# A recurrent layer's input projection: eight of its twelve plain chunks written as seven half products

## The chip, the cores and the metric

One core of a Trainium2 chip runs the whole program in one launch. The metric is the device time of one execution in microseconds, as the median of several runs. The core has a matrix engine (TensorE, PE in the rows; its weight loads are PEld), three elementwise engines (VectorE or DVE, ScalarE or ACT, GpSimd or POOL), and DMA queues, of which the one of the sync engine (SP) carries the weights.

## The reference

A two-part network on 256 tokens of width 1024, all in fp32. First a block with gated linear attention, latent attention and a mixture of 64 experts; then two layers. Each of these has a feed-forward block, a mixer with attention over a memory of 256 rows, and a second feed-forward block, each followed by a layer norm. The mixer of the first layer is a short convolution, that of the second a recurrent cell (mLSTM). The recurrent mixer, cut to what the change touches:

```python
u = x @ w_in_mlstm                                 # 1024 x (4*768 + 8 + 256)
qk, v, o_pre, gates = split(u[:, :-256])           # 1536, 768, 768, 8 columns
qk = silu(causal_dwconv(qk, qk_conv_w))            # 4 taps, per column
q, k = split(qk, 2)                                # 4 heads of 192
h = mlstm_chunkwise(q, k, v, log_i, log_f)
h = (h - mean) * rsqrt(var + eps) * head_norm_g
tok = sigmoid(o_pre) * h
xa = memory_cross_attention(u[:, -256:], mem_kv)   # 4 heads of 64
x = layer_norm(alpha * x + concat(tok, xa) @ w_out)
```

## The kernel before

The weights stream through a ring of eight 1 MB chunks (`ring`, `load(i, ...)`): chunk i is loaded once chunk i-8 has been counted in the semaphore `spent`. A chunk of an input projection is 1024 rows by 256 columns. In the recurrent layer (`lstm`, one function for each engine) there are thirteen of them from `AT_LSTM` on: number 0 holds the memory attention's queries, 1 to 6 the 1536 query and key columns that are convolved, 7 to 9 the values, 10 to 12 the output gate.

**TensorE's order** (line 1736 on): the gates and chunks 0 and 1 by halves of the tokens, in between the transposes of the normalised second token tile, then `group` (L1607) for chunk 2, `scores` (L1626), `group` for 3 and 4, `turn_p` (transposes of the attention weights, L1634), `group` for 5 and 6, `attend` (L1644), eight products that spread the rows of the gates over partitions (L1766) and four small transposes. Then `token_group` (L1779), with operands exchanged so that tokens lie on partitions, for chunks 7, 8 and 9; the score products of the recurrent cell (L1802, L1806), which wait for all six activations (`silu`), for `xy_out` and for the eight exponentials (`wt`); `token_group` for 10; the products with the values (L1816); 11 and 12; and the output projection (L1650). A plain group has 32 instructions with 256 moving columns. PSUM has eight banks; the groups go through banks 0 to 3 in turn and wait there for `pad`, `col` and `va`, which count banks that have been read out.

**VectorE's order** (line 2278 on): `rows(4)` (scale and shift of the residual, L2011, L2012), the copy of the queries (L2195), some small fills, the gates' biases, and the semaphore `na` with L2288. Then `padded(g)` for g = 0 to 5: a copy of a chunk out of PSUM into `pad` (L2293) and, for each of its two column tiles, one scaling (L2297) and three multiply-adds (L2299) of the causal convolution. After `padded(0)` come five operations on four partitions (L2318 to L2323, two of them scans) that end in `em_in`, and then `highest` (the maximum of the attention scores, L2199); after `padded(1)` comes `shares` (L2205). At the end `values(n)` (L2312) copies the values, split where a head of 192 ends.

**ScalarE's order** (L1937 on): loads of the next norm's rows, the exponential and the logarithm of the gates, which waits for `na`; the exponential of `em`, which waits for `em_in`; eight exponentials of the scores (L1909), `p_out` (L1914), six activations (L1948), eight exponentials into `wt` (L1953), and the sigmoids of the output gate (L1957).

**GpSimd** has nothing in this layer before `wt`. It works in the convolution layer (lines 2406 to 2416): for each of eight chunks it makes four sums of blocks of 128 columns by 512 rows, in two buffers, after the normalised tiles are counted in `zn`. There `split` (L1697) does a chunk in seven half products of 4 by 128 rows and 128 tokens (56 instructions), from the chunk, the tokens, the four weight sums and four token sums (`token_sums`, L2124 to L2128). ScalarE's `keep` copies the first product out of its bank (L1922), and VectorE's `post` (L2224 to L2233) adds the seven into the four quarters of the result, each addition reading one operand from PSUM. The two sets of banks (2, 3 and 0, 1) alternate.

Of the kernel before, what the change touches and what calls it, by code (L numbers as in the profile page):

```python
# [1382 lines left out]
CU = {2: (0, 0), 1: (0, P), 4: (0, 2 * P), 3: (1, 0), 5: (1, P), 7: (1, 2 * P), 6: (1, 3 * P)}  # L1383
PLAIN, SPLIT = 2, 8
DB = {1: 0, 2: 1, 6: 2, 5: 3, 3: 4, 7: 5, 4: 6}
# [13 lines left out]
def whole(K, M, E, N, X, Y, out):  # L1399
# [36 lines left out]
    def extra(n):  # L1436
        return SPLIT if n else 0

# [6 lines left out]
    with nc.Block() as block:  # L1445
# [43 lines left out]
        def _(pe):  # L1489
# [20 lines left out]
            def ffn(n, j):  # L1510
# [31 lines left out]
                def mixed(c):  # L1542
                    pe.wait_ge(s["sum"], FPOS * n + 2 * c + 2)
                    for p in (3, 5, 7, 6, 4):
                        if c == 0 and p == 5:
                            pe.wait_ge(s["tx"], n + 1 + (n > 0))
                        product(c, p)
# [187 lines left out]
            def lstm():  # L1735
                at = AT_LSTM
                def gates(t):
                    for k in range(KD):
                        for f2 in range(2):
                            pe.matmul(ps[32 * f2:32 * f2 + HH, 0, t * P:(t + 1) * P], X.wgate[:, k, f2 * HH:(f2 + 1) * HH],  # L1740
                                      N.xT[:, k, t * P:(t + 1) * P], start=(k == 0), stop=(k == KD - 1))

                pe.wait_ge(ls["gates"], 16)
                first_tile(4)
                gates(0)
                tile_group(at, 1, 0)
                turn(4, 1)
                tile_group(at + 1, 2, 0)
                both_tiles(4)
                gates(1)  # L1750
                tile_group(at, 1, 1).then_inc(s["spent"], 1)
                tile_group(at + 1, 2, 1).then_inc(s["spent"], 1)
# [29 lines left out]

                pe.wait_ge(ls["pad"], 3)
                token_group(at + 7, 0)
                pe.wait_ge(ls["col"], 1)
                pe.wait_ge(ls["pad"], 4)
                token_group(at + 8, 1)
                pe.wait_ge(ls["pad"], 5)
                token_group(at + 9, 2)

# [17 lines left out]
                mm.then_inc(ls["sc_mm"], 1)  # L1808
                pe.wait_ge(ls["pad"], 6)
                token_group(at + 10, 3)  # L1810
                pe.wait_ge(ls["pt"], 4)
                for t in range(TT):
# [4 lines left out]
                mm.then_inc(ls["num_mm"], 1)  # L1817
                pe.wait_ge(ls["va"], 1)
                token_group(at + 11, 0)
                pe.wait_ge(ls["va"], 2)  # L1820
                token_group(at + 12, 1)
                pe.wait_ge(ls["va"], 3)
                pe.wait_ge(ls["hv"], 1)
# [24 lines left out]
        def _(a):  # L1848
            def load_rows(j):
                a.wait_ge(s["rows"], TT * j)  # L1850
                a.dma_start(N.b[:, :], rowb(j).partition_broadcast(P)).then_inc(moe.ld_rows, 16)
                a.dma_start(N.g[:, :], rowg(j).partition_broadcast(P)).then_inc(moe.ld_rows, 16)
# [84 lines left out]
            def lstm():  # L1937
                load_rows(5)
# [7 lines left out]
                for g in range(6):  # L1946
                    a.wait_ge(ls["conv"], g + 1)
                    a.activation(X.cv[:, 2 * g:2 * g + 2, :], X.cv[:, 2 * g:2 * g + 2, :], ACT.Silu).then_inc(ls["silu"], 1)  # L1948
                a.wait_ge(ls["bc_mm"], 1)
# [24 lines left out]
        def _(v):  # L1974
# [302 lines left out]
            def lstm():  # L2277
                at = AT_LSTM
                rows(4)
                queries(1, 1, at)  # L2280
                v.memset(X.va[:, :, :, HD:HD + 1], 1.0)
                for hh in range(HH):
# [6 lines left out]
                                       op1=ALU.min).then_inc(ls["na"], 1)  # L2289

                def padded(g):
                    v.wait_ge(s["spent"], at + 2 + g)
                    v.tensor_copy(X.pad[:, 2 * g:2 * g + 2, QE:QE + S], ps[:, (2 + g) % 4, :].rearrange("p (j t) -> p j t", j=2))\  # L2293
                     .then_inc(ls["pad"], 1)
                    v.wait_ge(ls["pad"], g + 1)
                    for m in (2 * g, 2 * g + 1):
                        c(v.tensor_scalar(X.cv[:, m, :], X.pad[:, m, QE:QE + S], qw(m, QE), None, ALU.mult))  # L2297
                        for q in range(QE):
                            i = v.scalar_tensor_tensor(out=X.cv[:, m, :], in0=X.pad[:, m, q:q + S], scalar=qw(m, q),  # L2299
                                                       in1=X.cv[:, m, :], op0=ALU.mult, op1=ALU.add)  # L2300
                            if m % 2 == 0 or q < QE - 1:
                                c(i)
                    i.then_inc(ls["conv"], 1)

                def values(n):
                    v.wait_ge(s["spent"], at + 8 + n)
                    for t in range(TT):
                        lo = n * FC
                        while lo < (n + 1) * FC:
                            hh, off = divmod(lo, HD)  # L2310
                            m = min(HD - off, (n + 1) * FC - lo)
                            i = v.tensor_copy(X.va[:, t, hh, off:off + m], ps[:, n, t * FC + lo - n * FC:t * FC + lo - n * FC + m])  # L2312
                            lo += m
                    i.then_inc(ls["va"], 1)

                padded(0)
                v.wait_ge(ls["lf"], 1)
# [85 lines left out]
        def _(g):  # L2403
            front.gpsimd(g)
            for n in range(8):
# [3 lines left out]
                wait_chunk(g, AT_CONV + PLAIN + n)  # L2409
                o, w = csum(n), w8(AT_CONV + PLAIN + n)  # L2410
                a11, a12, a21, a22 = w[:, 0:4, 0:P], w[:, 4:8, 0:P], w[:, 0:4, P:FC], w[:, 4:8, P:FC]
                first = K.pc.mark(g.tensor_tensor(o[:, 0], a21, a22, ALU.add))
# [23 lines left out]
def f(*shape):  # L2436
    return (shape, F32)


def network(nc, dram, out):  # L2440
    K = Kit()
    K.nc, K.dram = nc, dram
    with ExitStack() as ctx:
# [93 lines left out]
        place(nc, X, "x_", T[4], end, xp=f(P, TT * XH, NM), xpT=f(P, TT * XH, 2, P), pad=f(P, 12, S + QW - 1), cv=f(P, 12, S),  # L2537
              rowsel=f(HH, HH, P), wt=f(P, TT, HH, S), va=f(P, TT, HH, HD + 1))
        N.xT, N.b, N.act, N.hT, N.cb, N.us, N.xs, N.ud, N.sums, N.hs, N.p1, N.pd = X.xT, X.b, X.act, X.hT, X.cb, X.us, X.xs, X.ud, X.sums, X.hs, X.p1, X.pd
# [36 lines left out]
```

## Time and profile before

| | us |
|---|---|
| median of 3 runs | 2152.82 (2152.62 to 2153.84) |
| the profiled execution's own time | 2151.94 |
| its span | 2150.2 |
| TensorE busy | 1796.4 (84%) |
| VectorE busy | 887.2 (41%) |
| ScalarE busy | 217.2 (10%) |
| GpSimd busy | 63.2 (3%) |

Times in the rows are microseconds from the start of the span. The page cuts the span into 40 slices of 53.75 us; the recurrent mixer lies in slices 34 to 36. A time line names start, duration, engine, line, operation, output and inputs, shapes, count, and in brackets the engine's idle time before it. The chain of waits is followed back from the last instruction, and names what the end waited for at each moment.

### The profile page before, as it was taken

How to read it: one execution, taken by the hardware profiler on the slowest of the kernel's cores; microseconds unless marked ns; L12 is line 12 of the kernel's file. 1: busy time of each engine (PE TensorE's matmuls, PEld its weight loads, DVE VectorE, ACT ScalarE, POOL GpSimd, SP SyncE). 2: the span in 40 equal slices, each digit the busy share in tenths (PEclk: the TensorE clock that was granted, in tenths of full speed). 3: DMA queues.
4: the chain of work that ended last, by engine and by line, in shares of the span. 5: the costliest groups of instructions: out<-in, count | busy, mean ns of one | idle time of the engine just before them, and what ended most of it. 6: DMA issues, size and time to landing. Idle time of an engine off the chain costs nothing.

```text
span 2150.2 us, 26800 instructions
## 1 busy us (share of the span) xinstructions
PE 1796.4 (84%) x11688; PEld 1199.5 (56%) x11688; DVE 887.2 (41%) x1866; ACT 217.2 (10%) x415; POOL 63.2 (3%) x76
## 2 busy tenths in 40 slices
PE   9997666655665565556699999999999999999998
PEld 7753233222222221222299759799679957869973
DVE  3341111011011111110186756676777676447675
ACT  2520000000000000000110011100010002201000
POOL 1100000000000000000000006000000000000000
PEclk9998888788888877787899999999999999999999
DMA  9389999999999999999976444464545554425640
GB/s 278 113 338 421 423 428 425 428 428 427 428 426 428 428 427 428 428 427 427 395 234 208 175 161 141 155 206 167 178 156 186 187 176 157 137 82 179 206 175 25
DMA packets 187507, 604.42 MB, mean 281 GB/s; under 512 B 15025, under 2 KB 139371, under 8 KB 162299
## 3 DMA queue, kind: packets, MB, share of 16 engines
q1 hardware_dynamic: 181760, 595.25, 71.6%
q10 hardware_dynamic: 5627, 7.42, 1.0%
q8 instruction: 94, 1.54, 0.3%
q14 instruction: 26, 0.21, 0.0%
HBM read 601.60 MB, written 1.05 MB: 280 GB/s over the span
## 4 chain that ended last, share of the span: by engine, by line
PE 66%; DMA 31%; DVE 2%; SPq 1%; ACT 0%; issue 0%; DVEq 0%
PE banks L1524 26%; DMA e_W<-in_expert_w_gate 12%; PE banks L1555 12%; DMA e_W<-in_expert_w_down 10%; DMA e_W<-in_expert_w_up 9%; PE banks L1062 7%; PE banks L216 3%; PE banks L1074 3%; PE banks L1650 2%; PE banks L1779 2%; PE banks L1697 2%; PE banks L1607 2%; PE banks L1616 1%; PE banks L1044 1%; PE banks L428 1%; PE banks L435 1%
## 5 line engine op out<-in xcount | busy, mean ns | idle before, releaser
L1062 PE MATMUL banks<-e_W,e_xT 128*32 128x512 f32 x2048 | 283.4, 715 | 167.6 <-DMA e_W<-in_expert_w_gate 87.2
L1062 PEld LDWEIGHTS banks<-e_W,e_xT 128*32 128x32 f32 x2048 | 70.5, 129 | 367.7 <-issue 188.9
L1074 PE MATMUL banks<-e_W,e_hT 128*32 128x512 f32 x960 | 137.0, 735 | 134.6 <-DMA e_W<-in_expert_w_down 134.6
L1524 PE MATMUL banks<-x_xs,x_sums 128*128 128x128 f32 x2112 | 243.0, 275 | 0.0
L1524 PEld LDWEIGHTS banks<-x_xs,x_sums 128*128 128x128 f32 x2112 | 239.4, 192 | 0.0
L1524 PE MATMUL banks<-x_xT,x_ring 128*128 128x128 f32 x1408 | 164.4, 275 | 0.0
L1293 DVE TENSOR_TENSOR c_h<-c_h,banks 128x1024 f32<-128x1024 f32 x30 | 36.6, 1221 | 305.7 <-PE banks L1112 305.7
L1074 PEld LDWEIGHTS banks<-e_W,e_hT 128*32 128x32 f32 x960 | 37.8, 132 | 223.1 <-issue 223.1
L1524 PEld LDWEIGHTS banks<-x_xT,x_ring 128*128 128x128 f32 x1408 | 160.9, 192 | 1.5 <-issue 1.0
L1555 PE MATMUL banks<-x_sums,x_hs 128*128 128x512 f32 x264 | 125.0, 592 | 0.0
L1289 DVE TENSOR_TENSOR e_xT<-banks,e_fng 128x512 f32<-128x512 f32 x32 | 22.1, 691 | 234.7 <-PE banks L1044 234.7
L1333 DVE TENSOR_TENSOR e_hid<-e_act,banks 128x512 f32<-128x512 f32 x16 | 11.0, 688 | 247.0 <-PE banks L1062 247.0
L1524 PE MATMUL banks<-x_xT,x_sums 128*128 128x128 f32 x704 | 85.8, 275 | 0.0
L1524 PE MATMUL banks<-x_xs,x_ring 128*128 128x128 f32 x704 | 85.8, 275 | 0.0
L1555 PEld LDWEIGHTS banks<-x_sums,x_hs 128*128 128x128 f32 x264 | 50.2, 190 | 63.1 <-issue 63.1
L1524 PEld LDWEIGHTS banks<-x_xT,x_sums 128*128 128x128 f32 x704 | 82.1, 192 | 0.0
L1524 PEld LDWEIGHTS banks<-x_xs,x_ring 128*128 128x128 f32 x704 | 82.1, 192 | 0.0
L1555 PE MATMUL banks<-x_ring,x_hT 128*128 128x512 f32 x176 | 81.4, 592 | 0.0
L2146 DVE TENSOR_TENSOR x_us<-x_p,banks 128x256 f32<-128x256 f32 x44 | 18.5, 420 | 151.7 <-PE banks L1524 151.7
L1112 PE MATMUL banks<-e_y,e_mixT 128*128 128x512 f32 x120 | 55.5, 605 | 17.1 <-ACT e_y L1233 16.0
L1044 PEld LDWEIGHTS banks<-e_pick,k_u 128*128 128x128 f32 x512 | 58.4, 192 | 14.3 <-issue 14.3
L1044 PE MATMUL banks<-e_pick,k_u 128*128 128x128 f32 x512 | 61.4, 278 | 1.3 <-DVE e_pick L1303 1.3
(512 smaller groups left out, 2169.0 us busy)
## 6 DMA issues: line engine op xcount, KB each, us to landing
e_W<-in_expert_w_up SPq DMA_DIRECT2D x14, 8192.0 KB, 30.2
e_W<-in_expert_w_down SPq DMA_DIRECT2D x14, 8192.0 KB, 30.0
e_W<-in_expert_w_gate SPq DMA_DIRECT2D x14, 8192.0 KB, 30.2
x_ring<-in_ffn_w_gate SPq DMA_DIRECT2D x44, 1024.0 KB, 5.5
x_ring<-in_ffn_w_up SPq DMA_DIRECT2D x44, 1024.0 KB, 7.5
x_ring<-in_ffn_w_down SPq DMA_DIRECT2D x44, 1024.0 KB, 5.0
x_ring<-in_w_in_mlstm SPq DMA_DIRECT2D x13, 1024.0 KB, 5.2
x_ring<-in_w_in_conv SPq DMA_DIRECT2D x10, 1024.0 KB, 5.3
```

The source lines that it names most:

```text
L216: i = pe.matmul(o, lhs(k), rhs(k), start=(k == 0), stop=(k == KD - 1))
L1044: i = pe.matmul(ps[:, 4 + k // 4, (k % 4) * P:(k % 4 + 1) * P], K.u[:, t, k * P:(k + 1) * P], E.pick[:, t, :], start=(t == 0), stop=(t == ...
L1062: i = pe.matmul(ps[SLOT * j:SLOT * (j + 1), b, :], E.xT[:, x, k, SLOT * j:SLOT * (j + 1)], E.W[:, slot0 + j, k * DE:(k + 1) * DE], start=( ...
L1074: i = pe.matmul(ps[SLOT * j:SLOT * (j + 1), 2 + c, :], E.hT[:, f, SLOT * j:SLOT * (j + 1)], E.W[:, slot0 + j, f * D + c * 512:f * D + (c + ...
L1112: i = pe.matmul(ps[:, 6 - 2 * t + c, :], E.mixT[:, x, t, :], E.y[:, c * 512:(c + 1) * 512], start=True, stop=True)
L1293: return v.tensor_tensor(K.h[:, t, :], K.h[:, t, :], ps[:, 6 - 2 * t:8 - 2 * t, :].rearrange("p b n -> p (b n)"), ALU.add)
L1524: mm = pe.matmul(ps[:, bank, lo + which * P:lo + (which + 1) * P], a, b, start=(k == 0), stop=(k == 3))
L1555: mm = pe.matmul(ps[:, DB[p], :], a, b, start=(c == 0), stop=(c == NFC - 1))
L1607: mm = pe.matmul(ps[:, bank, f2 * S:(f2 + 1) * S], w8(i)[:, k, f2 * P:(f2 + 1) * P], N.xT[:, k, :], start=(k == 0), stop=(k == KD - 1))
L1650: mm = pe.matmul(yb(t, m), X.mixT[:, 2 * OUT_K[n] + k2, t * P:(t + 1) * P], w2(at + n)[:, k2, m * 512:(m + 1) * 512], start=(n == 0 and k2 ...
L1697: mm = pe.matmul(ps[:, base + b, lo:lo + P], l, r, start=(k == 0), stop=(k == 3))
L1779: mm = pe.matmul(ps[:, bank, t * FC:(t + 1) * FC], N.xT[:, k, t * P:(t + 1) * P], w8(i)[:, k, :], start=(k == 0), stop=(k == KD - 1))
```

## The change

Chunks 2 to 9 of the recurrent layer (five of the six convolved ones and the three value chunks) go through a `split` of their own. For the value chunks the two operands of each product are exchanged. GpSimd makes their weight sums after `zn` reaches 20, ScalarE keeps the first product, and VectorE's `post` writes the quarters into `pad` or `va` directly. `token_sums(4)` comes ahead of the queries, and `rows(4)` moves behind `na`. The queries' bank is 4 in place of 1, and chunk 1 goes to bank 1 in place of 2. On ScalarE `load_rows(5)` moves back and the activations stand between the `keep`s. The diff, without counter offsets and the GpSimd arithmetic that repeats the convolution layer's:

```diff
+                def split(n):
+                    i, base, m, values = at + 2 + n, 2 if n % 2 == 0 else 0, lsum(n), n >= 5
...
+                            if values:
+                                l, r = r, l
+                            mm = pe.matmul(ps[:, base + b, lo:lo + P], l, r, start=(k == 0), stop=(k == 3))
...
+                    wait_chunk(pe, i)
+                    if n == 1:
+                        pe.wait_ge(ls["na"], 1)
+                        pe.wait_ge(ls["pad"], 1)
+                    if n >= 2:
+                        pe.wait_ge(s["post"], done_l + n - 1)
+                    product(2)
+                    product(1).then_inc(s["lone"], 1)
+                    pe.wait_ge(cs["sum"], 8 + n + 1)
+                    product(3)
+                    if n == 0:
+                        pe.wait_ge(s["tx"], 5)
+                    product(5)
+                    product(7)
+                    product(6).then_inc(s["used"], 1)
+                    pe.wait_ge(s["kept"], kept_l + n + 1)
+                    product(4).then_inc(s["spent"], 1)
...
-                group(at + 2, 3)
+                split(0)
                 scores(1)
-                pe.wait_ge(ls["na"], 1)
-                group(at + 3, 0)
-                group(at + 4, 1)
+                split(1)
+                split(2)
                 turn_p(1)
-                pe.wait_ge(ls["pad"], 1)
-                group(at + 5, 2)
-                pe.wait_ge(ls["pad"], 2)
-                group(at + 6, 3)
+                split(3)
+                split(4)
                 attend(1)
...
-                token_group(at + 7, 0)
...
+                split(5)
+                split(6)
+                split(7)
...
ScalarE:
+                def keep(n):
+                    a.wait_ge(s["lone"], done_l + n + 1)
+                    if n >= 2:
+                        a.wait_ge(s["post"], done_l + n - 1)
+                    a.activation(N.p1[:, n % 2, 0, :], ps[:, 2 if n % 2 == 0 else 0, P:2 * P], ACT.Copy).then_inc(s["kept"], 1)
...
+                keep(0)
                 a.wait_ge(ls["na"], 1)
                 K.ac(a, a.activation(X.fe[:, :], X.fe[:, :], ACT.Exp))
                 a.activation(X.fe[:, :], X.fe[:, :], ACT.Ln, bias=K.eps[0:HH, 2:3]).then_inc(ls["lf"], 1)
                 a.wait_ge(ls["em_in"], 1)
                 a.activation(X.em[:, :], X.em[:, :], ACT.Exp, scale=-1.0).then_inc(ls["em"], 1)
+                keep(1)
                 exps(1)
+                keep(2)
+                load_rows(5)
+                gated(0)
                 p_out(1)
+                keep(3)
+                gated(1)
+                keep(4)
+                gated(2)
+                gated(3)
+                keep(5)
+                gated(4)
+                keep(6)
+                gated(5)
+                keep(7)
...
VectorE:
-                rows(4)
-                queries(1, 1, at)
+                token_sums(4)
+                queries(1, 4, at)
...
+                def post(n, o, o11=None):
+                    v.wait_ge(s["spent"], at + 2 + n + 1)
+                    v.wait_ge(s["kept"], kept_l + n + 1)
...
+                    u2 = K.vc.mark(v.tensor_tensor(u(0), one, prod(6), ALU.add))
+                    add(o(0, 0), one, prod(2))
...
+                    u3 = K.vc.mark(v.tensor_tensor(u(1), u(0), prod(7), ALU.add))
+                    u4 = K.vc.mark(v.tensor_tensor(u(2), u(0), prod(5), ALU.add))
...
+                    add(o(1, 1), u(1), prod(5))
...
+                    add(o(0, 1), u(2), prod(3))
+                    return add(o(1, 0), u(1), prod(4))
...
                 def padded(g):
+                    if g == 0:
+                        v.wait_ge(s["spent"], at + 2)
+                        v.tensor_copy(X.pad[:, 0:2, QE:QE + S], ps[:, 1, :].rearrange("p (j t) -> p j t", j=2)).then_inc(ls["pad"], 1)
+                        v.wait_ge(ls["pad"], 1)
+                    else:
+                        post(g - 1, lambda f2, t: X.pad[:, 2 * g + f2, QE + t * P:QE + (t + 1) * P]).then_inc(s["post"], 1)
+                        v.wait_ge(s["post"], done_l + g)
...
+                    post(5 + n, out).then_inc(s["post"], 1)
+
+                rows(4)
                 padded(0)
...
                 values(0)
+                values(1)
                 turned_out(1)
-                values(1)
                 values(2)
...
GpSimd:
+            for n in range(LSPLIT):
+                g.wait_ge(s["zn"], 20)
+                if n >= 2:
+                    g.wait_ge(s["used"], SPLIT + 6 * NFC + n - 1)
+                wait_chunk(g, AT_LSTM + 2 + n)
...
+                g.tensor_tensor(o[:, 3], a12, o[:, 1], ALU.subtract).then_inc(cs["sum"], 1)
...
```

## Rows read from the trace of the kernel before

**Rows 1.** The page, span in 40 slices: TensorE's busy tenths and granted clock.
```profile
PE   9997666655665565556699999999999999999998
...
PEclk9998888788888877787899999999999999999999
```

**Rows 2.** Busy time by stretch: PE, PEld, DVE, ACT, POOL; PEclk; DMA share; GB/s.
```profile
1812.00:1835.00 23.00, 23.00 (x118) 19.85 (x117) 19.53 (x36) 7.66 (x21) 0.00 (x0) 1.00 0.53 166
1835.00:1855.00 20.00, 20.00 (x111) 16.83 (x109) 12.69 (x28) 5.98 (x7) 0.00 (x0) 1.00 0.46 145
```

**Rows 3.** The chain of waits, recurrent layer: start, us, what, instructions.
```profile
1812.86 6.91 PE banks L1607 x32
...
1821.69 14.01 PE banks L1607 x64
...
1855.26 20.92 PE banks L1779 x96
...
1891.33 13.83 PE banks L1779 x64
```

**Rows 4.** Time lines of VectorE and ScalarE, recurrent layer.
```profile
1800.98 1.22 DVE L2011 TENSOR_TENSOR c_h<-c_h,n_g 128x1024 f32<-128x1024 f32 x1
...
1809.32 0.69 DVE L2195 COPY x_qx<-banks 128x512 f32<-128x512 f32 x1 [3.47 <-PE banks L1616]
...
1811.65 0.41 DVE L2288 SCALAR_TENSOR_TENSOR x_fe<-x_fx 4x256 f32<-4x256 f32 x1
1812.89 0.69 DVE L2293 COPY x_pad<-banks 128x512 f32<-128x512 f32 x1 [0.83 <-PE banks L1616]
1813.62 0.35 DVE L2297 TENSOR_SCALAR x_cv<-x_pad,n_lnT 128x256 f32<-128x256 f32 x1
...
1817.41 0.40 DVE L2318 SCALAR_TENSOR_TENSOR x_fx<-x_fx,x_fe 4x256 f32<-4x256 f32 x1
...
1821.74 2.29 DVE L2199 TENSOR_REDUCE x_xmx<-banks 128x8 f32<-128x2048 f32 x1 [1.61 <-PE banks L1626]
...
1828.88 2.29 DVE L2205 TENSOR_TENSOR x_xp<-x_xp,x_xsum 128x2048 f32<-128x2048 f32 x1
...
1857.87 2.60 ACT L1953 ACTIVATE x_wt<-banks,x_col 128x256 f32<-128x256 f32 x8
```

**Rows 5.** The chain of waits, two chunks of the convolution layer.
```profile
1321.03 12.51 PE banks L1697 x112
```

**Rows 6.** Time line of VectorE, the convolution layer's `post`: first and last of seven.
```profile
1327.38 0.29 DVE L2224 TENSOR_TENSOR x_us<-x_p,banks 128x128 f32<-128x128 f32 x1 [0.47 <-PE banks L1697]
...
1328.57 0.28 DVE L2233 TENSOR_TENSOR x_wt<-x_us,banks 128x128 f32<-128x128 f32 x1
```

**Rows 7.** Time lines of VectorE and GpSimd around two weight sums, convolution layer.
```profile
1310.25 0.49 DVE L2244 SCALAR_TENSOR_TENSOR x_cv<-x_pad,n_lnT,x_cv 128x256 f32<-128x256 f32 x1
...
1310.77 1.57 DVE L2244 SCALAR_TENSOR_TENSOR x_cv<-x_pad,n_lnT,x_cv 128x256 f32<-128x256 f32 x1
...
1312.38 1.24 DVE L2242 TENSOR_SCALAR x_cv<-x_pad,n_lnT 128x256 f32<-128x256 f32 x1
...
1317.04 3.10 POOL L2412 TENSOR_TENSOR x_csum<-x_ring 128x512 f32<-128x512 f32 x1 [0.88 <-issue]
...
1318.92 0.28 DVE L2224 TENSOR_TENSOR x_us<-x_p,banks 128x128 f32<-128x128 f32 x1
```

**Rows 8.** Time line of GpSimd: a sum's first operation, and another's last.
```profile
1285.40 1.28 POOL L2412 TENSOR_TENSOR x_csum<-x_ring 128x512 f32<-128x512 f32 x1 [1193.85 <-DVE c_h L1993]
...
1322.69 1.60 POOL L2416 TENSOR_TENSOR x_csum<-x_ring,x_csum 128x512 f32<-128x512 f32 x1
```

**Rows 9.** TensorE in the expert stage: time line, and a stretch as in rows 2.
```profile
1037.73 3.64 PE L1062 MATMUL banks<-e_W,e_xT 128*32 128x512 f32 x32 [1.46 <-DMA e_W<-in_expert_w_up]
1047.69 5.34 PE L1062 MATMUL banks<-e_W,e_xT 128*32 128x512 f32 x32 [6.32 <-DMA e_W<-in_expert_w_up]
...
1047.60:1048.60 1.00, 0.91 (x8) 0.25 (x12) 0.00 (x0) 0.00 (x0) 0.00 (x0) 0.50 1.04 434
```

More of the change, by code:

```diff
@@ L1383 @@
 CU = {2: (0, 0), 1: (0, P), 4: (0, 2 * P), 3: (1, 0), 5: (1, P), 7: (1, 2 * P), 6: (1, 3 * P)}
-PLAIN, SPLIT = 2, 8
+PLAIN, SPLIT, LSPLIT = 2, 8, 8
 DB = {1: 0, 2: 1, 6: 2, 5: 3, 3: 4, 7: 5, 4: 6}
@@ L1436, in extra, with lsum @@
     def extra(n):
-        return SPLIT if n else 0
+        return SPLIT + LSPLIT if n == 3 else SPLIT if n else 0
+    done_l = SPLIT + 3 * NFC
+    kept_l = SPLIT + 3 * (NFC + 1)
+    def lsum(n):
+        return (X.lsum1 if n % 2 else X.lsum0)[:, :, :].rearrange("p j (k f) -> p j k f", k=4)
     def csum(n):
@@ L1545, in mixed @@
                         if c == 0 and p == 5:
-                            pe.wait_ge(s["tx"], n + 1 + (n > 0))
+                            pe.wait_ge(s["tx"], n + 1 + (n > 0) + (n == 3))
                         product(c, p)
@@ L1808, in lstm @@
                 mm.then_inc(ls["sc_mm"], 1)
-                pe.wait_ge(ls["pad"], 6)
+                pe.wait_ge(s["post"], done_l + 7)
                 token_group(at + 10, 3)
+                pe.wait_ge(s["post"], done_l + 8)
                 pe.wait_ge(ls["pt"], 4)
@@ L2289, in lstm, with add @@
                                        op1=ALU.min).then_inc(ls["na"], 1)
-                def padded(g):
[L2292 to L2295, printed above, removed]
+                def post(n, o, o11=None):
+                    v.wait_ge(s["spent"], at + 2 + n + 1)
+                    v.wait_ge(s["kept"], kept_l + n + 1)
+                    if n:
+                        v.wait_ge(s["post"], done_l + n)
+                    base = 2 if n % 2 == 0 else 0
+                    prod = lambda p: ps[:, base + CU[p][0], CU[p][1]:CU[p][1] + P]
+                    u = lambda i: N.us[:, i, 0, :]
+                    one = N.p1[:, n % 2, 0, :]
+                    u2 = K.vc.mark(v.tensor_tensor(u(0), one, prod(6), ALU.add))
+                    add(o(0, 0), one, prod(2))
+                    v.wait_ge(K.vc.sem, u2)
+                    u3 = K.vc.mark(v.tensor_tensor(u(1), u(0), prod(7), ALU.add))
+                    u4 = K.vc.mark(v.tensor_tensor(u(2), u(0), prod(5), ALU.add))
+                    v.wait_ge(K.vc.sem, u3)
+                    add(o(1, 1), u(1), prod(5))
+                    v.wait_ge(K.vc.sem, u4)
+                    add(o(0, 1), u(2), prod(3))
+                    return add(o(1, 0), u(1), prod(4))
+                def add(o, x, y):
+                    if len(o.shape) == 3:
+                        halves = lambda ap: ap.rearrange("p (a b) -> p a b", a=2)
+                        return v.tensor_tensor(o, halves(x), halves(y), ALU.add)
+                    return v.tensor_tensor(o, x, y, ALU.add)
+                def padded(g):
+                    if g == 0:
[5 more added lines that the diff above has]
+                        v.wait_ge(s["post"], done_l + g)
                     for m in (2 * g, 2 * g + 1):
@@ L2305, in values, with out @@
                 def values(n):
[L2306 to L2314, printed above, removed]
+                    def out(f2, t):
+                        hh, off = divmod(n * FC + f2 * P, HD)
+                        if off + P <= HD:
+                            return X.va[:, t, hh, off:off + P]
+                        at_pad = X.va[:, t, :, :].rearrange("p h e -> p (h e)")
+                        lo = hh * (HD + 1) + off
+                        return at_pad[:, lo:lo + 2 * (P // 2 + 1)].rearrange("p (a b) -> p a b", a=2)[:, :, 0:P // 2]
+                    post(5 + n, out).then_inc(s["post"], 1)
+                rows(4)
                 padded(0)
@@ L2410, in _ @@
                 o, w = csum(n), w8(AT_CONV + PLAIN + n)
+                a11, a12, a21, a22 = w[:, 0:4, 0:P], w[:, 4:8, 0:P], w[:, 0:4, P:FC], w[:, 4:8, P:FC]
+                first = K.pc.mark(g.tensor_tensor(o[:, 0], a21, a22, ALU.add))
+                g.tensor_tensor(o[:, 2], a11, a21, ALU.subtract)
+                g.wait_ge(K.pc.sem, first)
+                K.pc(g, g.tensor_tensor(o[:, 1], o[:, 0], a11, ALU.subtract))
+                g.tensor_tensor(o[:, 3], a12, o[:, 1], ALU.subtract).then_inc(cs["sum"], 1)
[4 more added lines that the diff above has]
+                wait_chunk(g, AT_LSTM + 2 + n)
+                o, w = lsum(n), w8(AT_LSTM + 2 + n)
                 a11, a12, a21, a22 = w[:, 0:4, 0:P], w[:, 4:8, 0:P], w[:, 0:4, P:FC], w[:, 4:8, P:FC]
```

38 lines of the change are left out of this document (20 added, 18 removed).

## The prediction, as put on record before the change was timed

> **What bounds the kernel now.** I read the page's slices first: in the second half TensorE is busy nine tenths or more of every slice but one, at the full granted clock [rows 1]. So the recurrent layer is worth what it takes off TensorE, as long as nothing else becomes late. Then the stretches of that layer: from 1812 to 1855 us TensorE is busy all 43 us; VectorE is busy 19.5 of the first 23 us and 12.7 of the next 20; GpSimd does nothing [rows 2]. The chain of waits says the same: from 1812.9 to 1905.2 it runs through TensorE lines [rows 3], so VectorE has slack there, and the question is how much of it the change eats. The last views are the time lines of VectorE and ScalarE in this stretch, and the convolution stage, which already computes its chunks in seven half products and so holds the price of nearly each new operation [rows 4 to 8].
>
> **What TensorE saves.** A chunk of 256 columns costs 7.0 us now: 14.01 us for two, 20.92 us for three of the transposed kind [rows 3]. In the convolution stage two chunks in half products (112 instructions) took 12.51 us, 0.112 us each, so 6.26 a chunk [rows 5]. I take 6.98 less 6.26, times eight: 5.8 us less. Bound: 6.91 and 7.0 less 6.26 leave 0.65 to 0.75 each, 5.2 to 6.0. The exchanged operands of the value chunks I take at the same price, since both kinds of plain group cost 6.9 to 7.0. This alone would be -0.27%.
>
> **What VectorE gets.** Per recurrent input chunk there was one 0.69 us copy out of PSUM and eight operations of the depthwise convolution, 3.8 us together [rows 4]. The copy becomes seven additions of 0.28 us that overlap: 1327.38 to 1328.85, and 1.57 us until the next dependent operation may start [rows 6]. So +0.9 us per chunk for five padded chunks; a value chunk's 0.9 us copies become 1.6. 1.57+3.8 = 5.4 us is still under TensorE's 6.26. Taken alone it fits.
>
> Token sums (four operations, 2.6 us bare) stand ahead of the queries' copy, which had 3.5 us of idle before it at 1809.32; the rows moved out of there, so the head is free of charge: even if each sum is doubled by GpSimd beside it, they end near 1807. But the two scalings and shifts per tile in `rows(4)` (four operations of 1.22, 4.9 us) now stand between the gates (`na`, 1812.06) and the first padded chunk. That moves the copy of the first chunk from 1812.89 to 1816.95: +4.1 us on everything behind it on VectorE.
>
> **What GpSimd does to VectorE.** The trace shows it in the convolution stage. While GpSimd runs a weight sum (four operations of 1.27 or more, some 5.2 us [rows 8]), VectorE operations with two SBUF inputs, and scalings from SBUF, go at GpSimd's pace: ahead of the sum a multiply-add took 0.49, beside it 1.57, and a scaling 1.24 [rows 7]. Additions that read PSUM stay at 0.28 beside a GpSimd operation, and a wide 2.29 us VectorE operation stretches a GpSimd one to 3.10 [rows 7]. Each sum thus lets some four convolution operations through and adds nearly 1 us to each: +3.6 us if it falls on convolution work, nothing if it falls on the seven additions. The Trainium skill says the same ("GPSIMD Engine Reference", section "Key points"): GpSimd shares its SBUF interfaces with VectorE and contends with instructions that have two SBUF inputs or run in a two-port mode. By that rule all eight convolution operations of a group are exposed and the posts are not; the trace agrees in each case it has. Worst case 5.4+3.6 = 9.0 us per chunk against 6.26.
>
> GpSimd itself is not late: sum n starts when the sixth product of chunk n-2 is done and is wanted 0.9+6.3+1.8 = 9.0 us later; the sums take 5.1 to 7.3 us [rows 7, 8]. Sums 0 and 1 start at about 1797.3, after the last normalised quarter, and are long done.
>
> **The sum, in the times of this trace.** TensorE is unchanged until 1812.86.
> 1. Chunk 0 to 1819.1, scores (1.93) to 1821.05, chunk 1 to its last product at 1826.4. That product waits for `keep(1)`, which ScalarE has queued behind the exponential of `em`, which waits for VectorE's `em_in`. `em_in` now: rows to 1816.95, copy to 1817.6, the first group's eight operations (sum 2 starts at 1818.2 and covers five of them, +3.7) to 1825.1, then five small ones, of which two or three meet sum 3: 4.4 instead of 2.7. So 1829.5; exponential 0.41, keep 0.3: 1830.2. **TensorE waits 3.8.**
> 2. Chunk 2 needs post 0 (its two banks). VectorE first does the maximum over the scores (2.45), then post 0 (1.57): 1833.5. TensorE was ready at 1831.1. **Waits 2.4.** This one follows from the first whatever the contention, once `em_in` is the last to come.
> 3. Convolution 1 and the 2.3 us shares fall in a gap of GpSimd (sum 4 starts at 1838.9) and end at 1839.8, as chunk 2 does. No wait. Turning 1.8, chunk 3 from 1841.6 to 1847.9.
> 4. Post 1 to 1841.4, convolution 2 with sum 4 and the head of sum 5 (four slow operations) to 1848.6, post 2 to 1850.2. **Chunk 4 waits 2.3.**
> 5. Chunk 4 to 1856.4; attention, row and column products 3.9, in which VectorE catches up; chunks 5 and 6 to 1872.8. Convolution 5 meets sum 7 (+3.3) and ends at 1872.6, post 5 at 1874.4. **Chunk 7 waits 1.6**, ends at 1880.6.
> 6. The score products followed the value chunks at 1876.2 before [rows 3] and start at 1880.6: 10.1 of waits less 5.7 is +4.4, and I write 4.5 for the rounding of the starts. ScalarE's eight exponentials (table 1.28, then 2.60 [rows 4]) behind `keep(7)` end at 1880.4, just in time; what follows has the same operations in the same order, so the delay is carried whole.
> 7. The first two waits leave TensorE with 0.9 us of work in 7.1. After a pause of 6.3 us in the expert stage the clock row stands at 0.50, 1.2 GHz, and 32 products took 5.34 us against 3.64 after a pause of 1.5 [rows 9]. I put 1.7 on chunk 2; the wait of step 4 swallows all but 0.4. The Trainium skill's "TensorE: Matmul & The Clock Gate" (part 1) has the rule that an idle array falls to half its clock; no row here shows whether a pause of 3.8 does it.
>
> So +4.9 on the profiled execution, 2151.94 (span 2150.2 and 1.7 around it): 2156.8. The median of the runs is 0.9 above that execution, which makes 2157.7. Two unchanged chunks exchange their banks (1 to 4, 2 to 1), priced at nothing from row to row: between -0.3 and +0.5, since bank 4 was read out at 1788. The row selector and the sums lie in space that no queued reader holds then: nothing, up to +0.5.
>
> **The rivals.**
> *Forecast: VectorE becomes the bound in this stage (0.56).* +4.3 to +9. Inside it, the lower clock costing more: if it holds through chunk 2 and the turning, +3.4 instead of 1.7, the sum is +6.4.
> *Part of the waits (0.30).* Sums fall more on posts than on convolutions, or small 4-partition operations are not held: `em_in` by 1827 and steps 4 or 5 without a wait. Waits of 2 to 9 us: -3.7 to +4. For it: where a sum falls depends on tenths of a microsecond. Against it: step 2 needs nothing but a late `em_in`.
> *Faster (0.14): GpSimd's sums hardly slow VectorE here.* Place: the first group. If its operations stay at 0.35 and 0.49, `em_in` comes at 1824.2, before the 1825.7 from which it decides; then only chunk 2 waits, 0.9, and the scores start at 1871.4: -4.7, 2148.1. For it: 5.4 us of VectorE per chunk fits under 6.26. Against it: the slow operations of [rows 7]. That the convolution stage keeps its density beside the same sums speaks for it too, but that stage has three groups of six such operations, and this one six groups of eight.
> *The sums or half products do not run as said.* A TensorE bound of 6.98 again would add 5.8; nothing speaks for it: the same instructions ran at 0.112 us each [rows 5]. Taken into the upper edge.
>
> A measurement of this kernel tells 0.2% (4.3 us, 2148.5 to 2157.1) from no change. My forecast lies just over that edge, so the chances are 0.14 faster, 0.32 same, 0.54 slower (0.02 of the first case falls under the edge). Range 2149.5 to 2162.5: it leaves out the better part of the faster case and waits of twice the size.
>
> **What would show it.** In the profile after: eight chunks of about 6.26 us; TensorE idle before a last product of chunk 1, put down to ScalarE's keep or to VectorE's small row operations; idle before chunks 2, 4 and 7, put down to the post additions; the convolution line's mean up from 0.49 to 0.8 or more with a maximum near 1.5; score products starting at 1880 to 1883 by the span's clock. If the convolution line's mean stays under 0.55, the contention is refuted and with it the sign. If waits for the sums show on TensorE, GpSimd's pace was mis-sized. If TensorE is idle over 10 us there, the phases were worse than I have them.

## The result, and the profile after

The changed kernel took 2157.19 us (median of 16 runs, 2156.19 to 2159.82), the kernel before 2152.86 (16 runs, 2151.97 to 2154.67): a ratio of 1.002 with a 95% interval of 1.0013 to 1.0026. It is 0.20% slower; the forecast was 2157.7. The profiled execution of after took 2157.13, with a span of 2155.4, against 2151.94 and 2150.2.

The same two stretches as in [rows 2], in the profile after (columns as there):

```profile
1812.00:1835.00 23.00, 18.91 (x150) 17.87 (x150) 22.27 (x33) 8.68 (x21) 11.02 (x8) 0.90 0.48 153
1835.00:1855.00 20.00, 19.54 (x166) 19.37 (x165) 19.36 (x34) 6.26 (x12) 10.71 (x8) 0.95 0.56 185
```

VectorE, which had 3.5 and 7.3 us free there, is now busy 41.6 of the 43 us. TensorE has gaps, and its granted clock is below 1. The chain of waits, which ran through TensorE without a break in [rows 3], leaves it at 1810 and comes back at 1850 (start, us, what):

```profile
1812.78 1.22 DVE c_h L2063
...
1817.67 0.70 DVE x_pad L2372
...
1819.31 1.42 DVE x_cv L2380
1820.76 1.42 DVE x_cv L2380
...
1828.19 1.30 DVE x_em L2405
1829.50 2.21 DVE x_xmx L2251
...
1850.15 6.49 PE banks L1762 x56
...
1860.63 20.58 PE banks L1762 x168
1881.21 2.76 PE banks L1835 x16
```

These are the prediction's stations in its order: the rows (L2063), the copy of the first chunk, slowed multiply-adds, `em_in` (L2405), the maximum of the scores (L2251). The score products (L1835) started at 1876.18 before. TensorE's time line has the waits (in brackets: idle time before, and what ended it):

```profile
1813.48 1.95 PE L1762 MATMUL banks<-x_xT,x_ring 128*128 128x128 f32 x16
...
1830.15 1.96 PE L1762 MATMUL banks<-x_xs,x_ring 128*128 128x128 f32 x8 [2.77 <-ACT x_p L1973]
...
1833.43 3.76 PE L1762 MATMUL banks<-x_xT,x_ring 128*128 128x128 f32 x16 [1.32 <-DVE x_pad L2367]
...
1850.15 2.02 PE L1762 MATMUL banks<-x_xT,x_ring 128*128 128x128 f32 x16 [0.47 <-DVE x_pad L2367]
...
1860.56 3.38 PE L1762 MATMUL banks<-x_ring,x_xT 128*128 128x128 f32 x16
```

Sixteen instructions of this kind take 1.95 at full clock; 3.76 and 3.38 are the lower one. The windows say it too (columns as in [rows 2]; 0.50 is 1.2 GHz). The granted clock fell at 1830.3, just behind the first wait, and was whole again at 1837.1; the second stretch runs from 1861.1 to 1864.4:

```profile
1830.10:1833.50 3.40, 2.03 (x9) 1.76 (x9) 3.33 (x10) 1.56 (x7) 3.02 (x3) 0.53 0.09 10
1833.50:1837.00 3.50, 3.50 (x17) 3.50 (x18) 3.25 (x8) 2.19 (x10) 0.00 (x0) 0.50 0.85 290
1862.00:1864.00 2.00, 2.00 (x12) 2.00 (x11) 1.85 (x5) 0.03 (x1) 0.00 (x0) 0.50 0.00 0
```

And VectorE's convolution by line (busy us, mean ns of one); the first line is the multiply-adds in the kernel before:

```profile
L2299 DVE SCALAR_TENSOR_TENSOR x_cv<-x_pad,n_lnT,x_cv 128x256 f32<-128x256 f32 x36 | 17.4, 485 | 1.3
...
L2380 DVE SCALAR_TENSOR_TENSOR x_cv<-x_pad,n_lnT,x_cv 128x256 f32<-128x256 f32 x36 | 30.2, 839 | 1.3
L2378 DVE TENSOR_SCALAR x_cv<-x_pad,n_lnT 128x256 f32<-128x256 f32 x12 | 6.9, 573 | 0.4
L2367 DVE TENSOR_TENSOR x_pad<-x_us,banks 128x128 f32<-128x128 f32 x15 | 3.4, 277 | 0.0
```

GpSimd's time line shows what runs beside them: the first operation of sum 2 stands over the first slowed multiply-add (1819.31), the last one of sum 3 over a post, the seven additions that read PSUM (1831.81 to 1833.28):

```profile
1819.14 1.30 POOL L2506 TENSOR_TENSOR x_lsum<-x_ring 128x512 f32<-128x512 f32 x1 [9.14 <-issue]
...
1831.93 1.26 POOL L2510 TENSOR_TENSOR x_lsum<-x_ring,x_lsum 128x512 f32<-128x512 f32 x1
```

The posts keep their 0.28.

### The profile page after: what moved, and what is told of

Its sections match the earlier page's. It is cut to its first block, busy times and chain, and to the rows that moved or that the text cites. A ratio compares the mean times of both kernels' runs of the same rounds, so it can differ in the third digit from the quotient of the medians.

```text
span 2155.4 us, 27289 instructions
## 1 busy us (share of the span) xinstructions
PE 1797.2 (83%) x11880; PEld 1205.9 (56%) x11880; DVE 915.2 (42%) x1909; ACT 218.9 (10%) x423; POOL 108.0 (5%) x108
## 3 DMA queue, kind: packets, MB, share of 16 engines
HBM read 601.60 MB, written 1.05 MB: 280 GB/s over the span
## 4 chain that ended last, share of the span: by engine, by line
PE 64%; DMA 32%; DVE 3%; issue 0%; ACT 0%; SPq 0%; DVEq 0%; POOL 0%; POOLq 0%
PE banks L1530 26%; PE banks L1561 12%; DMA e_W<-in_expert_w_gate 11%; DMA e_W<-in_expert_w_down 10%; DMA e_W<-in_expert_w_up 10%; PE banks L1062 7%; PE banks L1074 3%; PE banks L216 3%; PE banks L1656 2%; PE banks L1703 2%; PE banks L1762 1%; PE banks L1622 1%; PE banks L1816 1%; DVE x_cv L2380 1%; PE banks L428 1%; PE banks L435 1%
## 5 line engine op out<-in xcount | busy, mean ns | idle before, releaser
L2494 POOL TENSOR_TENSOR x_csum<-x_ring 128x512 f32<-128x512 f32 x8 | 12.2, 1528 | 1211.3 <-DVE c_h L2045 1194.6
## 6 DMA issues: line engine op xcount, KB each, us to landing
e_W<-in_expert_w_up SPq DMA_DIRECT2D x14, 8192.0 KB, 30.2
```

## The experiments

All are timed against the kernel before on the same chip, but for the last two, which are one execution each. The kernel before stood at 2152.81 in the series of experiments 1 to 4, at 2152.33 in that of 5 to 7 and of the first version of 8, and at 2153.05 in that of the second version and of 9. Differences from the changed kernel (2157.19) are differences of medians across these series.

**1. Is ScalarE's order the cause?** The second `keep` goes ahead of the exponential that waits for `em_in`.

```
                 a.activation(X.fe[:, :], X.fe[:, :], ACT.Ln, ...).then_inc(ls["lf"], 1)
+                keep(1)
                 a.wait_ge(ls["em_in"], 1)
                 a.activation(X.em[:, :], X.em[:, :], ACT.Exp, scale=-1.0)...
-                keep(1)
```

> The changed kernel with one edit: ScalarE's keep(1) stands ahead of its wait for em_in. My theory (VectorE is the bound; chunk 2 waits for post 0, which stands behind em_in and the maximum on VectorE): the 2.8 us wait in front of chunk 1's last product goes, and chunk 2 starts at the same time as before the edit (1833.4 in the changed kernel's trace), so its wait becomes some 5 us in one piece; the whole time stays within 1 us of the changed kernel's 2157.2. Rival (ScalarE's queue is the cause of the first losses): 2.8 us and half of the clock's 2.7 come back, 2153 to 2154.5.

Measured: 2159.89 (2157.45 to 2160.26), ratio 1.0031 [1.0019, 1.0044]. Its TensorE time line:

```profile
1833.72 3.75 PE L1762 MATMUL banks<-x_xT,x_ring 128*128 128x128 f32 x16 [5.16 <-DVE x_pad L2367]
...
1875.93 3.06 PE L1762 MATMUL banks<-x_ring,x_xT 128*128 128x128 f32 x16 [2.19 <-DVE x_va L2366]
```

The wait of 2.77 is gone and stands, with the next one, as 5.16 in front of chunk 2. ScalarE only passed on what VectorE owed. The kernel even became 2.7 us slower than the changed one, more than the 1 us expected, with a longer stretch at the low clock, a new wait before chunk 7 and the low clock behind that too (3.06 for 1.95).

**2. Is it the place of the rows?** The four scalings and shifts go behind `turned_out(1)`, and ScalarE's loads of the next rows behind the exponentials into `wt`.

```
-                rows(4)
                 padded(0)
...
                 turned_out(1)
+                rows(4)
```

> The changed kernel with the residual's scale and shift (four VectorE operations, 4.9 us) moved from in front of the first padded chunk to behind the second value chunk, and ScalarE's loads of the next norm's rows moved behind the eight exponentials into wt. My theory (a late VectorE start): the first convolution group runs before weight sum 2 begins, em_in comes at about 1821 by the changed kernel's clock instead of 1829.5, the waits before chunk 1's last product and before chunk 2 (2.8 and 1.3 us) go and with them the low clock on chunk 2 (2.7 us); 1 to 3 us of it come back as waits before chunks 4 to 7. 2151 to 2153.5, so about the kernel before. Rival (GpSimd's contention alone is the cause, the rows only shift it): less than 2 us gained, 2155 to 2157.

Measured: 2154.88 (2154.46 to 2155.43), ratio 1.001 [1.0001, 1.0019]: 2.3 us less than the changed kernel, between the two expectations. The VectorE head became 4.9 us shorter, and the first convolution group ran ahead of the sum at its old pace, but `em_in` came only 3.5 us earlier (1826.0 instead of 1829.5 on ScalarE). The logarithm was late, which cost VectorE 1.05: `keep(0)` stands first in ScalarE's queue, and the exponential and logarithm with their two table loads end at 1819.3. More came from the sum, which now fell on the five small operations: they took 6.6 us in place of 2.7.

```profile
1819.34 1.39 DVE L2399 SCALAR_TENSOR_TENSOR x_fx<-x_fx,x_fe 4x256 f32<-4x256 f32 x1 [1.05 <-ACT x_fe L1982]
1820.76 1.67 DVE L2400 TENSOR_TENSOR_SCAN x_fe<-c_ones,x_fx 4x256 f32<-4x256 f32 x1
```

The waits of TensorE:

```profile
1830.35 3.58 PE L1762 MATMUL banks<-x_xT,x_ring 128*128 128x128 f32 x16 [2.06 <-DVE x_pad L2367]
...
1847.77 2.02 PE L1762 MATMUL banks<-x_xT,x_ring 128*128 128x128 f32 x16 [1.18 <-DVE x_pad L2367]
...
1872.75 2.02 PE L1762 MATMUL banks<-x_ring,x_xT 128*128 128x128 f32 x16 [1.81 <-DVE x_va L2366]
```

**3. Is it GpSimd's sums?** For the third to the eighth split chunk GpSimd makes one column in place of four sums; the sums of the other two, made before the layer, stay. The output of those chunks is not the reference's.

```
+                if n >= 2:
+                    g.tensor_tensor(o[:, 3, 0, 0:1], w[:, 4, 0:1], o[:, 1, 0, 0:1], ALU.subtract).then_inc(cs["sum"], 1)
+                    continue
```

> The changed kernel with GpSimd's weight sums left out for the third to eighth split chunk (one column of the last sum is still computed; the products read the sums of the first two chunks), all else in place. My theory: without them VectorE's convolution operations take 0.35 and 0.49 us throughout, em_in comes 3 to 4 us earlier, only chunk 2 still waits, about 1 us, and the time is 7 to 9 us under the changed kernel's: 2148 to 2150.5, below the kernel before. Rival (the moved rows are the whole cause and the contention is hidden): 0 to 2 us gained, 2155 to 2157.

Measured: 2149.62 (2148.26 to 2150.5), ratio 0.9983 [0.9974, 0.9992]: 7.6 us less than the changed kernel, with every VectorE instruction of it still there. Convolution line and the one wait left:

```profile
L2380 DVE SCALAR_TENSOR_TENSOR x_cv<-x_pad,n_lnT,x_cv 128x256 f32<-128x256 f32 x36 | 17.5, 485 | 1.3
```
```profile
1829.31 2.02 PE L1762 MATMUL banks<-x_xT,x_ring 128*128 128x128 f32 x16 [0.57 <-DVE x_pad L2367]
```

In this profile no block of products ran at the low clock. So the price of the change is what GpSimd's sums do to VectorE, with the waits and the low clock that follow, not the posts and not the rows by themselves.

**4. The rows alone.** In the kernel before, `rows(4)` goes from the head of the layer to behind `na`.

> The kernel before with one edit: rows(4) stands behind na, in front of the first padded chunk, as in the changed kernel. My theory: the same 4.1 us of delay on VectorE are harmless while nothing on TensorE waits on a post and no sum runs: shares end just before the transposes of the attention weights, 0 to 0.5 us more than the kernel before. Rival (the rows' place costs by itself): 2 to 4 us more.

Measured: 2152.92 against 2152.81, ratio 1.0001 [0.9992, 1.001]. Where VectorE has slack, the 4.9 us cost nothing.

**5. GpSimd's sums alone.** The kernel before, with eight times four additions of the sums' size on GpSimd, on data of their own: the first two groups at once, the others one for each chunk that TensorE finishes.

> The kernel before, with GpSimd doing eight groups of four additions of the size of the weight sums on a buffer of its own, paced by the input chunks, and no half products: the contention alone. My theory: VectorE's convolution operations go to 1.4 us while it runs, as in the changed kernel, but TensorE waits only for banks read out four groups earlier, so most of it is hidden: 0 to 2 us over the kernel before. Rival (contention costs the same wherever VectorE is slowed): 7 us or more.

Measured: 2157.29, ratio 1.0016 [1.0007, 1.0025], in two groups: 2153.5 to 2155.3 (five runs) and 2157.3 to 2158.5 (six). That is more than the 0 to 2 us expected. The profile fell in the upper group (2158.29); its TensorE:

```profile
1867.00 15.54 PE L1779 MATMUL banks<-x_ring,x_xT 128*128 128x256 f32 x64 [3.23 <-DVE x_col L2332]
```

The convolutions slipped (816 ns for a multiply-add in place of 485) until the small copy of `col`, behind `padded(5)`, came at 1866.8 instead of 1855.8, and 13.98 us of products took 15.54 behind that wait, the first of them at a granted clock of 0.50. Additions on GpSimd that nobody uses cost this kernel 5.0 us by the medians, 3.4 by the ratio; with two groups of times the two differ.

**6. and 7. The best order, with and without sums.** Everything that VectorE and ScalarE do in the first 20 us is put in the order in which it is wanted: exponential and logarithm ahead of `keep(0)`, both keeps ahead of the `em_in` wait, the row operations ahead of the first convolution, post 0 ahead of the maximum, the rows late. Version 7 also leaves the six sums out, as in 3.

```
+                v.tensor_copy(X.pad[:, 0:2, QE:QE + S], ...).then_inc(ls["pad"], 1)
                 v.wait_ge(ls["lf"], 1)
...
                 v.tensor_tensor(X.em[:, :], X.fe[:, :], X.Mr[:, :], ALU.add).then_inc(ls["em_in"], 1)
+                padded(0)
+                post(0, ...).then_inc(s["post"], 1)
                 highest(1)
```

> All eight chunks in half products, with every order that I blame mended: exponential and logarithm of the gates ahead of keep(0), keep(1) ahead of the wait for em_in, the five small row operations ahead of the first convolution group, post 0 ahead of the maximum, the rows late as in the run before. My theory (with sums on GpSimd VectorE's load is larger than TensorE's, whatever the order): the waits before chunks 1 to 3 change into one before the transposes of the attention weights, of 4 to 7 us, and the score products start near 1880 again: 2154 to 2157, no better than with the rows alone moved (2154.9). Rival (the order is the cause): all waits go, 2147 to 2150.

> The same reordered kernel with GpSimd's weight sums left out for the third to eighth split chunk (one column is computed; the products read the sums of the first two chunks). My theory: no wait of TensorE is left in the stage and the whole saving of 5.7 us shows: 2147 to 2148. Against the reordered kernel with its sums that is the price of the contention alone, 7 to 9 us. Rival (order): no difference between the two.

Measured: 2157.72 (2157.18 to 2159.43), ratio 1.0025 [1.0016, 1.0034], with sums; 2147.28 (2146.74 to 2149.54), ratio 0.9975 [0.9965, 0.9984], without. The first is 0.7 above its expected range, the second inside. In 6 there is one large wait, before the turning of the attention weights, and the low clock behind it (16 transposes take 1.91 at full clock):

```profile
1841.31 3.68 PE L1640 MATMUL banks<-c_ident,x_xp 128*128 128x128 f32 x16 [6.74 <-DVE x_xp L2257]
```

Reordering thus moves the debt to whatever VectorE does last, and 10.4 us (7 to 9 were expected) lie between the two kernels, which differ only in what GpSimd adds.

**8. Fewer half products: the values alone.** Three chunks, whose posts stand where VectorE has no convolution behind them.

```
-PLAIN, SPLIT, LSPLIT = 2, 8, 8
+PLAIN, SPLIT, LSPLIT = 2, 8, 3
...
-                    i, base, m, values = at + 2 + n, 2 if n % 2 == 0 else 0, lsum(n), n >= 5
+                    i, base, m, values = at + 7 + n, 2 if n % 2 == 0 else 0, lsum(n), True
```

> One part alone: only the three value chunks go in half products; the six convolved ones stay plain groups with the order of the kernel before. GpSimd's three sums start once four convolution groups are done; token sums stand ahead of the last convolution group. My theory: each half-product chunk saves 0.7 us of TensorE and the posts of the value chunks fall where VectorE has little else, so nothing waits: 1.5 to 2.2 us under the kernel before, 2150.6 to 2151.4. Rival (half products lose in this layer wherever they stand, by their own copies, sums and clock): at or above the kernel before.

Measured: 2157.46, ratio 1.0023 [1.0014, 1.0032], far above the expected 2150.6 to 2151.4, by a flaw of the edit: it let the first value chunk wait for `col` and for the last padded chunk. Two things had delayed those: GpSimd's sums beside a convolution group (7.6 us for 3.8), and the four token sums (2.5 us), which stood ahead of the last group.

```profile
1860.71 3.78 PE L1762 MATMUL banks<-x_ring,x_xT 128*128 128x128 f32 x16 [4.70 <-DVE x_col L2405]
```

Without that wait, with the token sums one group earlier, and with one sum made before the layer, one in the gap after the fourth convolution and one late:

> Half products for the three value chunks alone (the nine other chunks as in the kernel before); the first value chunk no longer waits for the padded rows of the layer's later part, the wait that cost 4.70 us in the version before it. GpSimd makes two of the three weight sums while the scans and the padded rows are not under way. Theory (the half products give what they save, 0.72 us a chunk, and the loss of the changed kernel lies in what its additions on GpSimd slow and in the low clock behind the waits): no wait of over 0.5 us ahead of a value chunk and full clock, so 3 x 0.72 = 2.2 us less than the kernel before, 2150.0 to 2151.0 if it stands at 2152.5. Rival (half products cost more than they save wherever they stand, for instance by low clock behind the posts): 2153 or more.

Measured: 2151.55 (2150.57 to 2153.09), ratio 0.9992 [0.9983, 1.0001]. The interval includes 1, so this run alone shows no gain, and the median is 0.55 above the expected range. TensorE has no wait from 1812 to 1885. But the times fall in two groups (five of 2150.6 to 2150.9, six of 2151.6 to 2153.1), and its profile, from the upper one (2152.57), has the value chunks at 20.58 us where they took 20.92 as plain ones [rows 3].

**9. Five chunks.** The two whose sums are made before the layer, and the values. Of the orders of 6 it has two: the exponential and logarithm ahead of `keep(0)`, and the rows late. The sums of the first two value chunks wait for the fourth and the fifth convolution group.

```
+    LCH = [2, 3, 7, 8, 9]
...
+                if n == 2 or n == 3:
+                    g.wait_ge(ls["conv"], n + 2)
```

> Five chunks in half products: the two whose weight sums GpSimd makes before the layer begins (1798 to 1810 us of the changed kernel's profile) and the three value chunks; the other seven as before. The exponentials and the logarithm stand ahead of the kept chunk on ScalarE, the rows of the next part behind the turn. Theory (what is slowed by GpSimd's additions costs, not the half products): 5 x 0.72 = 3.6 us less, less small waits of up to 2 us together, so 2149 to 2151, below both kernels. Rival (the first two half chunks bring posts on VectorE ahead of the scans and with them a wait of 4 us or more before the turn, and low clock behind it): 2153 or more.

Measured: 2149.91 (2148.89 to 2152.26, 11 runs) against 2153.05, ratio 0.9984 [0.9975, 0.9993]. It beats both kernels, with the whole reference computed. Number, choice and order of the chunks change together here, so the gain is that of the whole. The chain of waits is TensorE's alone again:

```profile
1813.73 6.25 PE banks L1763 x56
1819.99 1.93 PE banks L1633 x16
1821.91 6.45 PE banks L1763 x56
1828.36 6.91 PE banks L1614 x32
...
1837.02 13.81 PE banks L1614 x64
...
1854.82 18.95 PE banks L1763 x168
1873.78 2.76 PE banks L1840 x16
```

**10. Does the low clock without a wait belong to the code?** The changed kernel and the values-only kernel once more.

> The changed kernel once more, for a second profile. Open is the stretch at the lower clock that stands at 1861 to 1864.8 us of its first profile, with no pause of TensorE of over 0.5 us ahead of it. Theory (this stretch comes and goes from execution to execution, as the times of the values-only kernel do: five of 2150.6 to 2150.9 us, six of 2151.6 to 2153.1): the waits are the same, within 0.5 us each, and the stretch is either there or not; if not, the score products start 1.6 us earlier than the first profile's 1881.1, and the low clock behind the waits of 2.8 and 1.3 us stays. Rival (it belongs to the code): the stretch stands in the same place at the same length.

> The values-only kernel once more, for a second profile; its first had TensorE without a wait from 1812 to 1885 us, and a granted clock of 0.5 from 1857.8 to 1860.8. Theory (from execution to execution): the stretch is missing or stands elsewhere, and its value products take 18.9 us and not 20.58, with a time near 2150.8 us. Rival (it belongs to the code): 20.6 us again in the same place.

Measured: 2156.74 and 2150.64. The changed kernel has its waits again (2.81, 1.20, 0.46 and 0.25), and the stretch at the low clock is there again, from 1860.0 to 1863.4. The values-only kernel does without it, same code, same place:

```profile
1857.00:1858.00 1.00, 1.00 (x9) 1.00 (x8) 0.00 (x0) 0.00 (x0) 0.00 (x0) 0.72 0.00 0
1858.00:1860.00 2.00, 2.00 (x11) 2.00 (x10) 0.00 (x0) 0.80 (x2) 0.00 (x0) 0.50 0.03 8
```
```profile
1857.00:1858.00 1.00, 1.00 (x11) 1.00 (x11) 0.00 (x0) 0.20 (x2) 0.00 (x0) 1.00 0.07 16
1858.00:1860.00 2.00, 2.00 (x20) 2.00 (x20) 0.00 (x0) 0.59 (x2) 0.00 (x0) 1.00 0.00 0
```

(First profile of it, then second.) Its three value chunks took 18.95 us in place of 20.58. So the stretch comes and goes from execution to execution in that kernel, and is worth 1.6 us. For the changed kernel two profiles with it leave open whether it is ever without.

## Why the prediction was right, step by step

The forecast (VectorE becomes the bound, 2157.7 against 2157.19) held in size and in mechanism: experiments 3 and 7 take GpSimd's sums away and get 7.6 and 10.4 us back. 2157.19 lies at the very edge (2157.1) that the prediction gave for telling slower from no change. The size is right partly by luck. The waits were put at 10.1 and came to 4.6, the low clock was put at 1.7, of which 0.4 would stay, and came to 4.3, and the saving was smaller than forecast. And the profiled execution of the changed kernel was 0.8 us late before this stage began: its chunk 0 started at 1813.48 and not at 1812.69, and the same 0.8 stands in the chain of waits at 1215 (1215.41 for 1214.62), in code that the change does not touch. The stage itself became 4.3 us longer (4.7 in the second profile), not the 4.9 of the forecast.

- *Saving, 0.72 us a chunk.* Too high by a tenth. The three value chunks took 18.95 for 20.92, 0.66 each. From the first split chunk to the score products the second profile of the values-only kernel is 1.90 us shorter than before, and the one with five 3.21: 0.63 and 0.64 a chunk. Eight make 5.2, not 5.8.
- *Step 1, wait before the last product of chunk 1, 3.8.* Measured 2.77, by `keep(1)` behind `em_in` as said. The rows took what was forecast, and so did the first group (7.5 us for 3.8), though four of its eight operations were slowed (1819.3 to 1824.9) and not five. The five small operations took 3.6 and not 4.4: only the last met a sum. That `em_in` still came at 1829.5, the predicted time, is luck, for the whole stage was 0.8 late. In the second profile of the changed kernel (experiment 10), whose chunk 0 began at 1812.75, `em_in` came at 1828.8, and the wait was 2.81: the forecast was a microsecond too long chiefly by the small operations.
- *Step 2, chunk 2 waits for post 0, 2.4.* Measured 1.32, chiefly because its predecessor ran at the low clock and came 0.9 later.
- *Step 3, no wait.* Right.
- *Step 4, chunk 4 waits 2.3.* Measured 0.47. VectorE was where the forecast had it, and chunk 4 began at 1850.15 for 1850.2; but TensorE was 1.8 later by the low clock on chunk 2, and so waited that much less.
- *Step 5, chunk 7 waits 1.6.* Measured none (0.25 in the second profile): the low clock of chunk 5 took its place, 1.6.
- *Step 7, the low clock nets +0.4.* This is the term that was mis-sized. The low clock took 0.9 on chunk 1's last product (1.96 for 1.06) and 1.8 on chunk 2 (3.76 for 1.95), and these 2.7 net nothing: they came out of the waits before chunks 2 and 4. The forecast's own numbers gave nothing net either, since a wait of 2.3 swallows 1.7 whole; no working leads to its 0.4. What stayed is 1.6 on chunk 5 (20.58 for 18.95), and of this nothing was foreseen.
- *Step 6, scores +4.5, carried whole.* From the first split chunk to the scores 67.64 for 63.32: +4.3. Of that, waits 4.6, low clock 4.3, saving -5.2; 0.6 is left over. Most of it is the overlap of the records: with no wait between them, blocks of 1.06 us follow each other by 0.89, and each of the three waits loses these 0.17.

The rule of the Trainium skill that was weighed ("GPSIMD Engine Reference", "Key points") was borne out on both sides: multiply-adds from SBUF went from 0.49 to 1.42, the PSUM-reading additions stayed at 0.28. The operations on four partitions, which the prediction left half open, are held as well (1.30 for 0.41, L2405; in experiment 2 four of the five). The faster rival named the right switch (if sums do not slow VectorE, -4.7): experiment 3 is that world, and came to -3.2 against its own before (in its profile the stretch from the first split chunk to the scores is 58.95 for 63.32, -4.4).

For the other rule of the Trainium skill, on the clock ("TensorE: Matmul & The Clock Gate", part 1), the trace now has the row that was missing: behind the wait of 2.77 the granted clock was 0.50, 1.2 GHz, from 1830.3 to 1837.1. The wait of 1.32 came when it had already fallen. It stood at 0.50 behind waits of 2.06 (experiment 2) and 2.19 (experiment 1) too; behind waits of 1.18 and 1.81 (experiment 2) and 0.57 (experiment 3) the products ran at full clock.

## What to carry to other kernels

An idle GpSimd is not free: its additions between SBUF operands ran VectorE's SBUF-to-SBUF work at a third of its speed here (1.42 for 0.49 us), and added 12.8 us to one line (30.2 against 17.4). Put such work where VectorE reads PSUM or waits, and split only as many chunks as that allows: five of eight gave -3.1 us where eight gave +4.3. When a wait disappears by reordering, look at the engine that owed it; if it is busy all through the stage, the wait comes back elsewhere, and the low clock behind it can make it cost more (experiment 1).

## What the runs showed of the hardware that was not expected

- A granted clock of 0.5 with TensorE busy before and behind it. Each such stretch began in the chunk that follows eight products on 4 partitions and four small ones of 4 columns: the changed kernel (both profiles), the values-only kernel (one of two), and version 7 (profiled at 2149.54, the top of its times), which has no wait and no GpSimd work there:

```profile
1854.00:1857.00 3.00, 3.00 (x16) 3.00 (x16) 0.57 (x2) 0.80 (x2) 0.00 (x0) 0.50 0.03 5
```

  The kernel before, and the profiles of experiments 1 to 6 and 9, have the same small products and no such stretch. What decides it is open; it was not tried to move these products. Its 1.6 us are near the gap between groups of times in several kernels here, the one before among them (2151.8 to 2152.8, and 2153.7 to 2154.1); that it makes these groups is not shown, and the start of this stage alone lies anywhere from 1812.7 to 1814.1 in these profiles.
- Additions on GpSimd that no one reads (experiment 5) cost about as much as the whole change: 5.0 us by the medians, 3.4 by the ratio, against 4.3, on a VectorE with 10.8 us of slack in the 43 us of [rows 2].
